# Keys and values of the memory rows in three float32r passes over parted operands

### What is the reference?

```python
def rms_norm(x, g):
    y = x * lax.rsqrt(jnp.mean(x * x, axis=-1, keepdims=True) + NORM_EPS)
    return y * g

mem_n = rms_norm(mem, norm_mem)              # (1, 256, 1024)
...
x = x + merged @ w_out[l]                    # (1, 512, 1024)
x = x + cross_attention(rms_norm(x, norm_xattn[l]), mem_n, xa_wq[l], xa_wkv[l], xa_wo[l])

def cross_attention(h, mem_n, wq, wkv, wo):
    q = (h @ wq).reshape(B, L, XA_HEADS, XA_HEAD)
    kv = (mem_n @ wkv).reshape(B, M, 2, XA_HEADS, XA_HEAD)
    k, v = kv[:, :, 0], kv[:, :, 1]
    s = jnp.einsum('bqhd,bkhd->bhqk', q, k) * (XA_HEAD ** -0.5)
    pr = jax.nn.softmax(s, axis=-1)
    o = jnp.einsum('bhqk,bkhd->bqhd', pr, v).reshape(B, L, D_MODEL)
    return o @ wo
```

### What does the change do?

The memory rows are written as a high and a low part (`MEMORY`) by their norm in w_out. `wk` takes these parts and pieces of weights: the first is made ahead in w_out, with its low part by VectorE, the others get their low parts from GpSimd. `wv` takes them too, with tiles of 256 columns in place of 512, where one tile of weights is two pieces of 4 k-tiles by 256 columns; the memory is the stationary side there, and both pieces of a tile are freed together.

```diff
--- before.py
+++ after.py
@@ -73,11 +73,11 @@
 
 
 SPLIT_TILES = [("w_rw", 3, DT), ("gates0", 4, DT), ("branch0", 8, MT), ("w_s5", 4, DT), ("gates1", 4, DT),
-               ("w_gla", 4, DT), ("branch1", 8, MT), ("gates2", 4, DT), ("branch2", 8, MT), ("w_out", 4, DT), ("wq", 4, DT), ("wo", 4, DT), ("ffn_up", 4, DT), ("ffn_down", 1, FT), ("q2", 4, DT),
+               ("w_gla", 4, DT), ("branch1", 8, MT), ("gates2", 4, DT), ("branch2", 8, MT), ("w_out", 4, DT), ("wk", 4, DT), ("wv", 2, DT), ("wq", 4, DT), ("wo", 4, DT), ("ffn_up", 4, DT), ("ffn_down", 1, FT), ("q2", 4, DT),
                ("k2", 2, DT), ("v2", 1, DT), ("wo2", 4, DT), ("ffn_up2a", 4, DT), ("ffn_down2a", 1, 8),
                ("ffn_up2b", 4, DT), ("ffn_down2b", 1, 8), ("ffn_up2c", 4, DT), ("ffn_down2c", 1, 6), ("wo3", 4, DT),
                ("ffn_up3", 4, DT), ("ffn_down3", 1, FT)]
-LOW_BY_GPSIMD_FROM = {"ffn_up": 2, "gates1": 1, "branch2": 1}
+LOW_BY_GPSIMD_FROM = {"ffn_up": 2, "gates1": 1, "branch2": 1, "wk": 1}
 
 
 class Count:
@@ -226,6 +226,8 @@
     k.WH, k.WL = (nc.alloc_sbuf_tensor_at("weights_" + x, [P, 2, DT * P], F32R, offset=top + 8 * n * DT * P)
                   for n, x in enumerate(("high", "low")))
 
+    k.MEMORY = [k.nc.alloc_sbuf_tensor_at("memory_" + x, [P, DT, MEM], F32R, offset=top - 4 * (2 - n) * DT * MEM)
+                for n, x in enumerate(("high", "low"))]
     k.MOD = k.sb("modulation", [P, ADA_TILES, 2])
     k.root_gain = k.sb("root_of_squared_gain", [P, DT])
     k.BANKS = k.ctx.enter_context(nc.psum_tensor("banks", [P, 8, 512], F32))
@@ -1033,9 +1035,9 @@
     s5(k, Y, G, WG)
     gla(k, Y, GKD, WG, G, M)
 
-    k.memory = Normed("memory", lambda t: X[:, t, CTX_], MEM, 5, lambda t: k.vec("norm_mem", t), lambda t: X[:, t, CTX_],
-                      part=None)
-    residual_linear(k, "w_out", k.H.operand(LAT), reload=True, norms=[k.memory], sums=[
+    k.memory = Normed("memory", lambda t: X[:, t, CTX_], MEM, 5, lambda t: k.vec("norm_mem", t),
+                      lambda t: (k.MEMORY[0][:, t, :], k.MEMORY[1][:, t, :]), part=None)
+    residual_linear(k, "w_out", k.H.operand(LAT), reload=True, norms=[k.memory], ahead=1, sums=[
         Squares("latent", lambda t: X[:, t, LAT], L, 4)])
     s.close()
     cross_attention(k)
@@ -2389,7 +2391,6 @@
     with ExitStack() as s0:
         H = Split(k, "normed", L, s0, first=CTX)
         with ExitStack() as s:
-            MN = X[:, :, CTX_]
             KT = k.sb("xa_keys", [P, DT, MEM], s)
             VT = k.sb("xa_values", [P, MEM // P, D], s)
             Q = k.sb("xa_queries", [P, DT, L], s)
@@ -2402,13 +2403,14 @@
 
             def memory_ready(pe):
                 pe.wait_ge(k.memory.ready.sem, k.memory.ready.at(0))
-            linear(k, "wk", [lambda kk: MN[:, kk, :]], keep_k, norms=[latent], begin=dict(tensor=memory_ready))
+            linear(k, "wk", [lambda kk: (k.MEMORY[0][:, kk, :], k.MEMORY[1][:, kk, :])], keep_k, norms=[latent],
+                   begin=dict(tensor=memory_ready), low_on="gpsimd", ahead=1)
 
             def keep_v(e, t, part, ps, at_):
-                e.eng.tensor_copy(VT[:, part, 512 * t:512 * t + 512], ps).then_inc(e.sem, e.tick())
+                e.eng.tensor_copy(VT[:, part, 256 * t:256 * t + 256], ps[:, 0:256]).then_inc(e.sem, e.tick())
                 e.eng.wait_ge(e.sem, e.now())
-            linear(k, "wv", [(lambda m: lambda kk: MN[:, kk, m * P:m * P + P])(m) for m in range(2)], keep_v, tiles=1,
-                   weights_move=True, ahead=2)
+            linear(k, "wv", [(lambda m: lambda kk: (k.MEMORY[0][:, kk, m * P:m * P + P], k.MEMORY[1][:, kk, m * P:m * P + P]))(m)
+                             for m in range(2)], keep_v, tiles=2, weights_move=True, ahead=2)
 
             def keep_q(e, t, part, ps, at_):
                 e.eng.tensor_copy(at(Q, t), ps[:]).then_inc(e.sem, e.tick())
```

### What does the profiler show before the change?

How to read it: one execution, slowest core, us unless ns; L and a number is a source line. 1 busy time by engine, 2 the same in 40 slices (tenths; PEclk the granted TensorE clock), 3 DMA queues, 4 the chain that set the end, 5 groups by cost and what they waited for, 6 DMA issues and landing times. The chain is left out here.

```text
span 3255.4 us, 49199 instructions
## 1 busy us (share of the span) xinstructions
PE 3070.9 (94%) x19874; PEld 2468.5 (76%) x19874; DVE 1667.3 (51%) x2654; ACT 1152.5 (35%) x1824; POOL 564.9 (17%) x473
## 2 busy tenths in 40 slices
PE   7988999999989999998988999999989999899998
PEld 5666765877657888776767788888878888678886
DVE  5643587455246664345663432332377877544332
ACT  4211354543123222345773311111254554432222
POOL 0000022011023441141552200000042233100000
PEclk9999999999999999998999999999989999899999
DMA  3476111223312222301000112112131121222222
GB/s 137 176 264 257 52 75 65 78 78 120 127 52 78 85 97 89 112 14 65 2 2 27 52 40 91 53 42 88 35 110 59 59 78 66 78 78 85 97 89 79
DMA packets 34145, 270.99 MB, mean 83 GB/s; under 512 B 3201, under 2 KB 5761, under 8 KB 14721
## 3 DMA queue, kind: packets, MB, share of 16 engines
q1 hardware_dynamic: 33920, 267.85, 22.8%
HBM read 263.64 MB, written 4.19 MB: 82 GB/s over the span
## 5 line engine op out<-in xcount | busy, mean ns | idle before, releaser
L797 PE MATMUL banks<-normed_high,weights_high 128*128 128x512 f32 (+1 forms) x2168 | 801.1, 378 | 24.9 <-ACTq L425 6.6
L797 PE MATMUL banks<-normed_low,weights_high 128*128 128x512 f32 (+1 forms) x2168 | 788.9, 372 | 0.0
L423 ACT ACTIVATE weights_high<-ring 128x1024 fp32r<-128x1024 f32 (+2 forms) x335 | 339.8, 1014 | 1012.8 <-PE banks L797 762.6
L313 DVE TENSOR_TENSOR weights_low<-ring,weights_high 128x1024 fp32r<-128x1024 f32 (+2 forms) x281 | 330.3, 1176 | 707.1 <-ACTq L425 690.5
L797 PE MATMUL banks<-normed_high,weights_low 128*128 128x512 f32 (+1 forms) x2168 | 498.2, 371 | 1.1 <-DVEq L445 1.1
L797 PEld LDWEIGHTS banks<-normed_high,weights_high 128*128 128x128 f32 x2168 | 411.0, 190 | 114.2 <-issue 17.1
L797 PEld LDWEIGHTS banks<-normed_low,weights_high 128*128 128x128 f32 x2168 | 411.3, 190 | 78.0 <-issue 4.3
L797 PEld LDWEIGHTS banks<-normed_high,weights_low 128*128 128x128 f32 x2168 | 381.1, 189 | 77.4 <-DVEq L445 1.5
L731 POOL TENSOR_TENSOR latent_total<-latent_total,latent_square 128x512 f32<-128x512 f32 x42 | 62.8, 1496 | 1185.9 <-ACTq L710 1185.9
L797 PE MATMUL banks<-ffn_hidden_high,weights_high 128*128 128x512 f32 (+1 forms) x704 | 251.2, 366 | 0.0
L797 PE MATMUL banks<-ffn_hidden_low,weights_high 128*128 128x512 f32 (+1 forms) x704 | 251.1, 366 | 0.0
(11 more groups left out here) (633 smaller groups left out, 4815.7 us busy)
## 6 DMA issues: line engine op xcount, KB each, us to landing
ring<-in_ada SPq DMA_DIRECT2D x48, 1024.0 KB, 6.6
ring<-in_ffn_up SPq DMA_DIRECT2D x22, 2048.0 KB, 8.0
ring<-in_hgrn SPq DMA_DIRECT2D x16, 1536.0 KB, 6.3
ring<-in_ffn_down SPq DMA_DIRECT2D x16, 1408.0 KB, 6.1
ring<-in_gates SPq DMA_DIRECT2D x6, 2048.0 KB, 8.2
ring<-in_wo SPq DMA_DIRECT2D x6, 2048.0 KB, 8.0
ring<-in_ffn_up2a SPq DMA_DIRECT2D x4, 2048.0 KB, 7.9
ring<-in_ffn_up2b SPq DMA_DIRECT2D x4, 2048.0 KB, 7.9
```

Source lines behind the costliest of these rows:

```text
L313: e.eng.tensor_tensor(out, x, hi.bitcast(F32), ALU.subtract).then_inc(e.sem, e.tick())
L423: e.eng.activation(self.by_k(k.WH), self.source(), ACT.Copy).then_inc(e.sem, e.tick())
L797: mm = pe.matmul(ps[:, 0:y.shape[-1]], w, y, start=(kk == 0 and n == 0), stop=(kk == kt - 1 and n == len(every) - 1))
```

### How fast was the old version?

| what | value |
|---|---|
| median of 3 runs | 3266.8 us (3260.22 to 3267.32) |
| span of the profiled execution | 3255.4 us |
| TensorE busy | 3070.9 us, 94% of the span |
| VectorE, ScalarE, GpSimd busy | 51%, 35%, 17% |
| w_out, from its first matmul | 743.5 to 792.3 us |
| wk | 794.5 to 822.4 us |
| wv | 822.4 to 849.8 us |
| one piece of weights of 128x1024: high part on ScalarE, low part on VectorE, on GpSimd | 1.06, 1.23, 2.4 us |
| granted clock, 744 to 748 us, 748 to 752 us, 752 to 756 us | 1.00, 0.57, 1.00 |
| idle of TensorE just before 749.06 us | 2.50 us |

### Faster or slower?

New time over old: 1.0043, so close to no change.

The changed kernel takes 3276.5 us (median of 6 runs, 3270.4 to 3281.6) against 3266.1 us for the kernel before, a ratio of 1.0043 (95% interval 1.0028 to 1.0058): slower by some 14 us (9 to 19), where the two medians alone lie 10.3 us apart. Timed once more, beside 17 executions of the kernel before, the ratio was 1.0055 (1.0039 to 1.0070), 18 us. That ratio is of five executions; a sixth took 13889 us and is left out.

A forecast was written before the change was run, and what follows sets the result against it. TensorE was taken to bound the stretch: stops of 9.8 (keys) and 5.7 us (w_out), 3.2 for clock and GpSimd, 9.3 for values, less 10.2 for cheaper products, give +17.8 us: 3285 us, range 3277 to 3294.

The forecast's parts named there:

- The products are cheaper: Keys and values on TensorE: three passes take 22.6 us each, 5.2 and 5.0 us less than plain float32.
- The stop at the keys: In wk, the second piece of weights waits for the latent norm's last rounding; TensorE idles some 9.8 us.
- The stop in w_out: In w_out, the memory norm's eight rounds delay the second piece to about 759.1; TensorE, free at 753.4, waits 5.7 us.
- The clock behind the stops: After the gaps at the keys and in w_out the clock falls to half; 1.7 and 0.9 us allowed.
- GpSimd's first low part: An allowance of 0.6 us for the first low part of weights that GpSimd makes.
- The values: In wv both buffers serve one tile, nothing parted ahead: three times about 2.6, once 0.3, 1.2 at queries, 9.3 us.
- Nothing hides the loss: Whole kernel: none of the +17.8 us is hidden, since TensorE sets the end.
- The way to the other side: ScalarE rounds pieces in time between the norm's roundings; only the 10 us gain remains, 3257 us; faster by over 0.2%: 3%.

### Why was the prediction right, and where its sum was off?

The change makes the kernel slower by 0.43% (0.28 to 0.58%), and by 0.55% when timed again; +17.8 us (0.5%) had been forecast, 3285 us with a range of 3277 to 3294. The median of 3276.5 us lies just under that range; the ratio, put on the 3266.8 us from which the forecast started, gives 3280.8 us. The main cause of the outcome is that parted products wait for work of ScalarE and VectorE that plain float32 products did not need. In w_out and wk the next piece of weights stands behind a norm in ScalarE's list; in wv a tile's weights can be parted only when TensorE has finished the tile before. TensorE stood idle 4.5 us in w_out, 9.4 us in wk and 8.4 us in wv and at the beginning of wq, and ran at half its clock behind the first two stops. Against this stand about 9 us of cheaper products. The stretch from w_out to the attention grew by 21.4 us. With the order of ScalarE's and VectorE's work changed and the products as they are, 13.2 us of it came back. For wv, whose handover no run changed, the cause rests on what its stops ended with in the trace.

- **The products are cheaper.** Forecast: 192 matmuls of 256 columns at 0.1175 us, 22.6 us instead of 27.8 and 27.6. Measured: the starts lie 0.12 us apart wherever nothing is awaited and the clock is full. Right, to within half a microsecond for each layer. The plain values took 27.1 us from their first product to the next layer's first, and not the 27.6 us of summed busy time, so the two layers saved about 9 us and not 10.2. Two halves of a plain product took 0.217 us each, 3.7 times 0.1175 us together. The Trainium skill's page "FP8 and Floating Point Precision", section "TensorE Precision Notes", speaks of four passes for true float32; the trace agrees nearly, and so three passes saved a fifth and not a quarter.
- **The stop at the keys.** Forecast: the second piece of weights comes only after the eighth rounding of the latent norm, 9.8 us of idle time. Measured: 9.43 us, and the piece that ended it was rounded right behind that eighth tile. Right.
- **The stop in w_out.** Forecast: the same with the memory's norm, 5.7 us. Measured: 4.50 us; the eight rounds took 0.73 us each and not 0.8, and the first tile ended about 0.2 us later in the stage than before. With only the norm's parts written, and keys and values as before, the kernel still lost 7.5 us of the stretch (ratio 1.0015, 1.0000 to 1.0030), so this is a cost of parting the memory rows and not of the keys.
- **The clock behind the stops was mis-sized.** Forecast: 1.7 and 0.9 us. Measured: ten matmuls of w_out started over 4.43 us, where 0.231 us each would be 2.3 us, so 2.1 us lost; 28 of wk over 6.1 us instead of 3.3, so 2.8 us lost. That is 4.9 us where 2.6 us had been allowed. The allowance came from the start after a stop of 2.5 us, where the granted clock was 1.00 again within 3 us; behind the 9.4 us stop the level of 1.2 GHz lasted 6.1 us. With the 0.9 us put to w_out, its part of the sum met the measured +6.6 us by luck: the stop was 1.2 us shorter and the clock's share 1.2 us larger than forecast. The 0.6 us for GpSimd's first low part did not come due: no wait for GpSimd shows behind the restart, where the high passes ran at half clock and lasted longer than its 2.38 us.
- **The values were mis-sized a little.** Forecast: stops of 9.3 us. Measured: a stop of 1.25 us before each of three tiles and before the queries, 0.9 to 1.25 us inside each of three tiles, and once 0.3 us, 8.4 us as the profile counts idle time. But wv takes 34.2 us with the last stop, where 22.6 + 9.3 = 31.9 us had been forecast: a stop costs more than its idle time, since a matmul lasts 0.28 us and its follower would have started after 0.12 us, and behind the stop the second start follows after 0.22 us; and one more wait of 0.2 us in each tile, for the second rounded piece, does not show as idle time.
- **Nothing hides the loss.** Right in the stretch, where the stages' differences of +6.6, +8.2, +7.1 and -0.5 us all reach the first score. There the loss was 3.6 us more than the sum of 17.8 us. In the whole time 14 and 18 us were measured. The rest of the kernel, the same code, took between 3099 and 3110 us from trace to trace, with half clocks of different length, so a part of the 21 us is covered by chance in single executions. How the 14 us of the first timing divide between chance and effect stays open, and that the whole came so near the sum is in part luck.
- **The way to the other side**, ScalarE between the roundings, was tried. With its order alone mended, w_out was back to 0.4 us over the kernel before (51.8 us), but wk stayed at 35.7 us and the ratio was 1.0039. It was not enough, because the latent norm holds more than ScalarE: VectorE empties the banks only behind it, so TensorE ran out after four tiles, and GpSimd's low parts held VectorE up: an operation of the norm of 0.75 us took 2.90 us beside one. With low parts and evictions moved between the norm's tiles too, wk took 29.3 us and the ratio was 1.0013. So the order of two engines' lists, and what goes with it, accounts for 12 to 13 of the 20 to 21 us. The kernel before had none of this to do: four plain key tiles last 13.8 us, longer than the 10.5 us of the latent norm on VectorE.

Over the norm's cost of 7.5 us, parted keys without parted values cost 6.8 us more and parted values without parted keys 5.3 us more; the three add to 19.6 us. No single stage is the cause.

### What carries over to other kernels?

A cheaper product is worth its difference only if its operands are ready: before a plain stage is made a parted one, list what its helpers have to do in that stage, in the order of their programs, and ask what a long job (a norm) stands ahead of. A stage with nothing to prepare may be the cover under which such a job runs; here the plain keys covered the latent norm, and the plain values let the first pieces of the queries be made early. If both buffers are freed only at the end of a tile, the preparation shows in full once for each tile, however fast it is.

### What did the runs show of the hardware?

GpSimd holds VectorE up. In the changed kernel with ScalarE's order alone mended, GpSimd made low parts of weights (2.4 us, two SBUF inputs) while VectorE worked at the latent norm. There a VectorE operation on SBUF rows lasted 2.83 and 2.90 us instead of 0.75 us, and ended some 0.55 us after GpSimd's end: it waited and then ran. The trace of the kernel before shows it too, in ffn_up, where the operations that read a bank are not held up and the one with two SBUF inputs is:

```profile
1109.73 2.40 POOL L313 TENSOR_TENSOR weights_low<-ring,weights_high 128x1024 fp32r<-128x1024 f32 x1 [3.16 <-ACTq L425]
1110.12 0.75 DVE L2667 SCALAR_TENSOR_TENSOR ffn_value<-banks,vectors,ffn_value 128x510 f32<-128x510 f32 x1
1110.90 1.78 DVE L2672 TENSOR_TENSOR ffn_value<-ffn_gate,ffn_value 128x512 f32<-128x512 f32 x1
```

An operation of this shape takes 0.69 us alone and ends here at 1112.68, 0.55 us after GpSimd's 1112.13. The Trainium skill's page "SBUF — State Buffer", section "SBUF: two separate sides", says that the two engines share a pair of ports as an exclusive lock for a whole instruction, which a VectorE operation with two SBUF inputs needs against a GpSimd operation that reads SBUF. These traces agree.

How long the clock's lower level (1.2 GHz) lasted after a stop did not follow from the length of the stop. In w_out it lasted 4.7 us behind a stop of 4.50 us, 6.1 us behind one of 4.05 us (only the memory norm parted) and 3.9 us behind one of 5.60 us (norm and values parted). Behind the stop of 9.43 us in wk it lasted 6.1 us in one trace of the changed kernel and 5.5 us in the other.
